# Causal attention of two heads at a time on half of TensorE's rows, a second home for transposed probabilities, and rotary swaps by DMA

## The chip, the cores and the metric

One core of a Trainium2 chip runs the whole program. The metric is the device time of one execution in microseconds; three executions of the kernel before took 1204.21, 1206.99 and 1207.85 us (median 1206.99).

## The reference, cut to what matters

Two transformer blocks run one after the other on a sequence of 512 tokens with 1024 features, in float32. Block 1 projects its input once and uses the pieces for two kinds of attention, eight heads of 64 features each:

```python
def forgetting_attention(q, k, v, f_logit):          # causal, eight heads
    cum = jnp.cumsum(jax.nn.log_sigmoid(f_logit), axis=1)
    s = einsum('bhqd,bhkd->bhqk', qb, kh) * scale
    s = s + cb[..., None] - cum[:, :, None, :]        # gate bias
    s = where(causal, s, -inf); p = softmax(s)
    return einsum('bhqk,bhkd->bhqd', p, vh)

def rope(x, positions):                               # queries and keys of the banded heads
    x1, x2 = x[..., :half], x[..., half:]
    return concatenate([x1 * cos - x2 * sin, x2 * cos + x1 * sin])

def sliding_window_sink_attention(q, k, v, sinks):    # window 128, a sink per head, two kv heads
    ...

oa = forgetting_attention(qa, ka, va, fa + b_fgate) * silu(za)
ob = sliding_window_sink_attention(rope(qb), rope(kb), vb, sinks) * silu(zb)
x = x + gate * rms_norm(concatenate([oa, ob]) @ w_out, g_post)
```

Block 2 (convolution, differential attention, cross-attention to a memory) follows and takes most of the time. The change doesn't touch it.

## The kernel before, in words

Every matrix product in float32 is made of three passes of a rounded type: each operand is split into a high part (ScalarE copies it into the rounded type) and a low part (VectorE subtracts the high part from the original), and TensorE adds high times low, low times high and high times high into the same bank (`three`, L459 to L461). Weights come in chunks of 128 columns by DMA into `raw`, ScalarE writes `wh` (L1083), VectorE `wl` (L1739).

The order of the work is written out by hand, engine by engine, and semaphores tie the engines together. Around the change, block 1's attention is a loop over steps `n`: 32 causal units (`FOX`: eight heads with four tiles of 128 queries; a unit is one head and one tile, its score row is 128 to 512 keys wide) and then 16 banded units. What TensorE does in step `n` is: transpose the probabilities of unit `n - 2` (`unit_turn`, L664), multiply a few pieces of the projections still to come (`pieces`; `FILLED[n]` says how many are done by then, 30 pieces of three matmuls for eight causal steps), multiply a finished head's probabilities by its values (`values_causal`), and compute the scores of unit `n` (`unit_scores`). The other engines run the same loop: VectorE takes the row maximum (`row_max`, L1897), ScalarE the exponential with its sum (`exp_unit`, L1283), VectorE divides by the sum (`normalise`, L1912), TensorE transposes, ScalarE copies the transpose's high part (`pth`, L1300), VectorE its low part (`ptl`, L1927). Tables such as `EVEN`, `ODD`, `SPLIT_V`, `SPLIT_O`, `MIX` and `ROTATE` say in which step a head's queries are split, values split, outputs mixed with their gate, and queries rotated.

A causal head has 64 features, so its scores contract over 64 rows. Before, TensorE uses all 128 rows for it: `qz` holds a chunk of two heads once for each head with the other head's rows zeroed, and each unit is three matmuls of 128 rows, a fourth that adds the gate bias (`sel` times `negcum`, 16-bit words in three parts on 72 rows, L629), and a mask on the diagonal (L630):

```python
three(o, (qz[:, side, 0, q_], qz[:, side, 1, q_]), (kp[c % 2][:, 0, 0:w], kp[c % 2][:, 1, 0:w]), True, False)
pe.matmul(o, sel[:, h, :], negcum[:, 0:w], start=False, stop=True)
```

There is one buffer for the transposed probabilities of a causal head (`pth`, `ptl`), so a head's copies wait for the values of the head before it. The rotation of the banded keys (`kb`) and of the four chunks of queries (`qb`) swaps the halves of each head by a float32 matmul with a signed permutation (`rotate`, L682); VectorE multiplies the raw rows by the cosine (`rope_cos`, L1962), the swapped rows by the sine (L1967) and adds (L1969). GpSimd computes the angles until 131 us and has nothing to do after that until block 1's output is there. Block 2's differential scores (L792 to L799) and the banded scores (L654) already run as pairs of 64-row matmuls, one head on rows 0 to 63, the other on rows 64 to 127.

## Time and profile before

| | |
|---|---|
| median of three runs | 1206.99 us |
| the profiled execution, its own time | 1206.12 us |
| its span, first to last instruction | 1204.0 us |
| busy, TensorE / VectorE / ScalarE / GpSimd | 1168.8 / 856.5 / 593.5 / 56.3 us |
| mean granted TensorE clock | 0.994 of full speed |
| block 1's causal steps | about 126 to 260 us |
| block 1's banded steps | about 260 to 330 us |

Matmuls overlap in the records, so a matmul's length is not what it costs: the distance from its start to the start of the next one is. A row of the timeline gives the start, the length, the engine, the line, the operation, the tiles (out first), the shapes and the count; what stands in brackets is idle time before it and what ended that.

### The profile page before, as it was taken

The page shows a single profiled execution, that of the slowest core. Times are in us where ns is not written, and L with a number is a line of the kernel's source. Part 1 is how long each engine was busy: PE and PEld are TensorE (multiplying, and loading weights), DVE is VectorE, ACT ScalarE, POOL GpSimd, SP SyncE. Part 2 cuts the span into 40 slices and gives each one's busy share as a digit, 9 for nine tenths or more (in the row PEclk, how much of TensorE's full clock was granted, in tenths as well). Part 3 has the DMA queues.
Part 4 walks back from the last instruction along what each step waited for, and adds up shares of the span by engine and source line. Part 5 has one row for each costly group of instructions (what it writes and reads, how often), then busy time and mean ns, then how long its engine had stood idle before and what let it go on. Part 6 is the DMA issues. An engine that isn't in the chain of part 4 may idle for free.

```text
span 1204.0 us, 17168 instructions
## 1 busy us (share of the span) xinstructions
PE 1168.8 (97%) x6522; PEld 983.5 (82%) x6522; DVE 856.5 (71%) x1423; ACT 593.5 (49%) x1071; POOL 56.3 (5%) x54
## 2 busy tenths in 40 slices
PE   5999999999899999999999999999999999999998
PEld 5899788886699897777777777888888888788898
DVE  5788676767957335789888895899779686863351
ACT  6654355445556446665766655322665313642230
POOL 3019300000000000000000000000000000000000
PEclk9899999999999999999999999999999999999999
DMA  9957221210155421222212224232321433223221
GB/s 363 377 189 246 73 69 53 71 53 19 35 178 182 149 87 38 88 71 88 70 36 88 70 71 165 81 105 88 104 71 54 140 105 102 91 88 105 89 90 49
DMA packets 35537, 129.18 MB, mean 107 GB/s; under 512 B 3968, under 2 KB 6272, under 8 KB 34944
## 3 DMA queue, kind: packets, MB, share of 16 engines
q1 hardware_dynamic: 32560, 112.74, 28.6%
q0 software_dynamic: 2608, 15.05, 3.4%
q8 instruction: 52, 0.85, 0.3%
q10 hardware_dynamic: 288, 0.31, 0.1%
q14 instruction: 29, 0.24, 0.1%
HBM read 121.78 MB, written 6.29 MB: 106 GB/s over the span
## 4 chain that ended last, share of the span: by engine, by line
PE 83%; DVE 9%; ACT 3%; DMA 3%; issue 2%; DVEq 0%; SPq 0%; ACTq 0%
PE bank L459 25%; PE bank L461 25%; PE bank L460 25%; PE bank L525 2%; DMA raw<-in_chunks 2%; DVE wl L1739 2%; PE bank L664 2%; PE bank L792 1%; ACT wh L1083 1%; DVE ca L2182 1%; DMA memx<-in_mem 0%; DVE ptl L1927 0%; ACT prob L1289 0%; DVE stat L1903 0%; PE bank L629 0%
## 5 line engine op out<-in xcount | busy, mean ns | idle before, releaser
L459 PE MATMUL bank<-hl,wh 128*128 128x512 f32 x880 | 360.7, 410 | 0.9 <-DVE u L2196 0.9
L461 PE MATMUL bank<-hh,wh 128*128 128x512 f32 x880 | 344.9, 392 | 0.0
L460 PE MATMUL bank<-hh,wl 128*128 128x512 f32 x880 | 343.6, 390 | 0.0
L1083 ACT ACTIVATE wh<-raw 128x1024 fp32r<-128x1024 f32 x185 | 191.3, 1056 | 193.2 <-PE bank L461 178.1
L1739 DVE TENSOR_TENSOR wl<-raw,wh 128x1024 fp32r<-128x1024 f32 x185 | 224.0, 1235 | 71.9 <-ACT wh L1083 71.2
L459 PEld LDWEIGHTS bank<-hl,wh 128*128 128x128 f32 x880 | 166.0, 189 | 38.7 <-issue 6.0
L461 PEld LDWEIGHTS bank<-hh,wh 128*128 128x128 f32 x880 | 165.4, 188 | 36.1
L460 PEld LDWEIGHTS bank<-hh,wl 128*128 128x128 f32 x880 | 166.2, 189 | 34.9 <-issue 4.3
L2182 DVE SCALAR_TENSOR_TENSOR ca<-u,vt,ca 128x512 f32<-128x512 f32 x232 | 157.9, 745 | 0.0
L459 PE MATMUL bank<-wl,hh 128*128 128x256 f32 (+1 forms) x352 | 100.5, 285 | 1.9 <-DVE cumt L1828 1.2
L460 PE MATMUL bank<-wh,hl 128*128 128x256 f32 (+1 forms) x352 | 99.3, 282 | 0.0
L461 PE MATMUL bank<-wh,hh 128*128 128x256 f32 (+1 forms) x352 | 99.3, 282 | 0.0
L460 PE MATMUL bank<-oh,wl 128*128 128x512 f32 (+1 forms) x256 | 94.2, 368 | 0.0
L461 PE MATMUL bank<-oh,wh 128*128 128x512 f32 (+1 forms) x256 | 94.1, 367 | 0.0
L1300 ACT ACTIVATE pth<-bank 128x384 fp32r<-128x384 f32 (+2 forms) x88 | 41.4, 470 | 78.8 <-PE bank L664 76.8
L459 PE MATMUL bank<-ol,wh 128*128 128x512 f32 x192 | 75.5, 393 | 0.0
L459 PEld LDWEIGHTS bank<-wl,hh 128*128 128x128 f32 x352 | 67.5, 192 | 3.0 <-issue 2.9
L460 PEld LDWEIGHTS bank<-wh,hl 128*128 128x128 f32 x352 | 67.5, 192 | 0.5 <-issue 0.5
L461 PEld LDWEIGHTS bank<-wh,hh 128*128 128x128 f32 x352 | 67.5, 192 | 0.0
L1927 DVE TENSOR_TENSOR ptl<-bank,pth 128x384 fp32r<-128x384 f32 (+2 forms) x88 | 46.5, 529 | 17.3 <-ACT pth L1300 16.8
L1525 ACT ACTIVATE prob<-bank,stat 128x128 f32<-128x128 f32 (+3 forms) x64 | 33.1, 523 | 49.2 <-DVE stat L2223 48.5
L459 PE MATMUL bank<-wl,oh 128*128 128x256 f32 x192 | 55.7, 290 | 1.0 <-DVE ytok L2059 0.7
(318 smaller groups left out, 1830.8 us busy)
## 6 DMA issues: line engine op xcount, KB each, us to landing
raw<-in_chunks SPq DMA_DIRECT2D x193, 512.0 KB, 3.7
ada_a<-in_chunks SPq DMA_DIRECT2D x8, 512.0 KB, 13.0
ada_b<-in_chunks SPq DMA_DIRECT2D x8, 512.0 KB, 13.0
x<-in_x POOLq DMA_DIRECT2D x4, 512.0 KB, 10.8
mem_scratch<-kvm POOLq DMA_DIRECT2D x1, 2048.0 KB, 8.2
x<-in_x POOLq DMA_DIRECT2D x1, 2048.0 KB, 8.0
x_scratch<-x POOLq DMA_DIRECT2D x1, 2048.0 KB, 6.7
kvm<-mem_scratch POOLq DMA_DIRECT2D x1, 2048.0 KB, 9.2
```

The costliest lines, as they stand in the source:

```text
L459: pe.matmul(o, a[0], b[1], start=start, stop=False, **kw)
L460: pe.matmul(o, a[1], b[0], start=False, stop=False, **kw)
L461: return pe.matmul(o, a[0], b[0], start=False, stop=stop, **kw)
L525: ins = pe.matmul(ps[bank][:, 0:n], ones_[:], x_, start=i == 0, stop=i == len(squares) - 1)
L664: ins = pe.transpose(ps[b][:, n * P:n * P + P], blk, ident[:])
L792: pe.matmul(outs[u_, m], qd[j % 2][half, q, q_], kd[half, j % 2, k, 0:w], start=n == 0, stop=False)
L1083: act.activation(wh[:, SLOT[nxt]], raw[:, RAW_SLOT[nxt]], ACT.Copy).then_inc(s.w_hi, 1)
L1300: act.activation(dst, view, ACT.Copy).then_inc(s.pt_hi, 1)
L1525: banks.empty(act.activation(prob[:, u_ % 2 if m == 0 else 2, 0:w], ps[banks.where[key][0]][:, 0:w], ACT.Exp, bias=stat[:, 0, col:col + 1] ...
L1739: dve.tensor_tensor(wl[:, w], raw[:, RAW_SLOT[nxt]], wh[:, w].bitcast(F32), ALU.subtract)\
L1927: banks.empty(dve.tensor_tensor(dst, view, hi.bitcast(F32), ALU.subtract), pt_key(u_))
L2182: ins = dve.scalar_tensor_tensor(dst, src, w, dst, ALU.mult, ALU.add)
```

## The change

- The two heads of a chunk are scored together. The zeroed copies `qz` go; the chunk is split once (`qd`, all 128 rows), and each pass is issued for rows 0 to 63 and rows 64 to 127, into two banks. Tiles 0 and 1 of both heads are one group, tile 2 of both one, tile 3 of both one: scores are issued in steps 0, 4 and 6 of eight, not in every step. A unit's number now counts head within tile (`causal`), and units 0 and 1 of a pair share banks with units 2 and 3 (`scores_at`).
- The gate bias is a 64-row matmul in the rounded float32 type: `negcum` keeps two parts (high, low) of the cumulated logarithms, once for each half of the rows; `sel` picks the head's two rows.
- Odd heads' transposed probabilities go to `oh[:, 4:8]` and `ol[:, 4:8]`, even ones stay in `pth` and `ptl` (`pt_of`); three score buffers `prob` instead of two.
- The rotation matmuls go. GpSimd issues four DMAs for each rotation that write the swapped rows into `rs`; ScalarE folds the sign into the sine; VectorE's sine product and addition move to the step after, behind the row maxima.
- The product of `gate` and `gp` moves from ahead of the loop to behind the first maxima; a few steps of splits, values and mixes move by one or two.

```diff
-FILLED = [15 * (n + 1) // 4 for n in range(FOX)]
+FILLED = [15 * (n // 2) // 2 + (8 if n % 2 else 3) - n % 2 * (n // 2 % 2 == 0) for n in range(FOX)]
-EVEN = {7: 1, 15: 2, 23: 3}
-ODD = {9: 1, 17: 2, 25: 3}
+FOX_Q = {6: 1, 12: 2, 19: 3}
-SPLIT_O = {11: 0, 19: 1, 27: 2, 35: 3, 40: 4, 44: 5, 48: 6, 51: 7}
-MIX = {4 * h + 6: h for h in range(8)}
+SPLIT_O = {12: 0, 20: 1, 28: 2, 36: 3, 40: 4, 44: 5, 48: 6, 51: 7}
+FOX_VALUES = {8 * (h // 2) + 8 + 2 * (h % 2): h for h in range(8)}
+MIX = {n + 1: h for n, h in FOX_VALUES.items()}
...
+def causal(u_):
+    c, r = divmod(u_, 8)
+    return 2 * c + r % 2, r // 2
+def scores_at(u_):
+    tt = causal(u_)[1]
+    return (P if tt == 1 else 0), P * (tt + 1)
...
+        pt_of = ((pth[:], ptl[:]), (oh[:, 4:8, :], ol[:, 4:8, :]))
...
-                three(o, (qz[:, side, 0, q_], qz[:, side, 1, q_]), (kp[c % 2][:, 0, 0:w], kp[c % 2][:, 1, 0:w]), True, False)
-                pe.matmul(o, sel[:, h, :], negcum[:, 0:w], start=False, stop=True)
+                tiles = (0, 1) if r == 0 else (r // 2,)
+                for side in range(2):
+                    banks.open(pe, 2 + side, ("S", u_ + side))
+                for n, tt in enumerate(tiles):
+                    at, w = scores_at(u_ + 2 * n)
+                    for q, k in ((0, 1), (1, 0), (0, 0)):
+                        for side in range(2):
+                            half = slice(HD * side, HD * side + HD)
+                            pe.matmul(ps[2 + side][:, at:at + w], qd[c % 2][half, q, q_], kp[c % 2][half, k, 0:w],
...
+                    for side in range(2):
+                        pe.matmul(ps[2 + side][:, at:at + w], sel[half, c, :], negcum[half, 0:w], start=False, stop=True,
...
-            def rotate(key):
-                banks.close(pe.matmul(ps[4][:], rot[:], qf[:, 0, :], start=True, stop=True), ("rot",) + key)
...
+            for n in sorted(ROTATE):
+                banks.wait_empty(pool, ROTATE[n])
+                for at in range(0, P, HD // 2):
+                    other = at ^ (HD // 2)
+                    pool.dma_start(rs[at:at + HD // 2, :], qf[other:other + HD // 2, 0, :]).then_inc(s.swapped, 16)
...
-            then(dve.memset(negcum[64:P, :], 0.0))
...
-                banks.empty(dve.tensor_tensor(rs, ps[4][:], sin[:], ALU.mult), ("rot",) + key)
-                banks.wait_empty(dve, ("rot",) + key)
+                dve.wait_ge(s.swapped, 64 * turned[0])
+                then(dve.tensor_tensor(rs, rs, sin[:], ALU.mult))
...
-                if 1 <= n <= FOX:
-                    row_max(n - 1)
+                if n < UNITS and n % 2:
+                    for u_ in range(n - 1, n + 3 if n <= FOX and n % 8 == 1 else n + 1):
+                        if n > FOX or n % 8 != 3:
+                            row_max(u_)
...
+                if n - 1 in ROTATE:
+                    rope_sin()
```

TensorE, the end of the first head's values and the score tiles behind them, before: the tile of 256 columns of the second head, all on 128 rows, and one transpose.

```order
L459 MATMUL bank<-ptl,vv 128x128
L460 MATMUL bank<-pth,vv 128x128
L461 MATMUL bank<-pth,vv 128x128
L459 MATMUL bank<-kp,qk 128x256 [waits emptied3]
L460 MATMUL bank<-kp,qk 128x256
L461 MATMUL bank<-kp,qk 128x256
L629 MATMUL bank<-negcum,sel 128x256
L630 MATMUL bank<-masks,ident_b 128x128
L664 MATMUL bank<-cst,prob 128x128 [waits emptied5,prob_ready]
```

After, the same place: both heads' tiles 0 and 1 of the next pair (the rows print 128 for the width of the result; a `kp,qk` row of x6 is three passes for two heads).

```order
L461 MATMUL bank<-ptl,vv 128x128
L462 MATMUL bank<-pth,vv 128x128
L463 MATMUL bank<-pth,vv 128x128
L635 MATMUL bank<-kp,qk 128x128 [waits emptied2,emptied3,emptied0,q_lo]
L635 MATMUL bank<-kp,qk 128x128 x5
L639 MATMUL bank<-negcum,sel 128x128 x2
L635 MATMUL bank<-kp,qk 128x256 x6
L639 MATMUL bank<-negcum,sel 128x256 x2
L644 MATMUL bank<-masks,ident_b 128x128 x4
L681 MATMUL bank<-cst,prob 128x128 [waits emptied6,prob_ready]
L681 MATMUL bank<-cst,prob 128x128 x3
```

Five matmuls for one tile of one head become twenty for four tiles of two heads, and the next three steps hold no scores; the maxima of four units now hang on this one group.

VectorE, causal step 28 and the rows around it, before (`stat` rows are maxima and reciprocals, `norms` is the swapped rows, `mx` a gated output, `kp` the rotated keys' low part):

```order
L1911 RECIPROCAL stat<-stat 128x1 [waits emptied2]
L1912 TENSOR_SCALAR prob<-prob,stat 128x384 [waits dve_step]
L1962 TENSOR_TENSOR qf<-qf,cos 128x512 [waits rope_out,q_lo,emptied1]
L1967 TENSOR_TENSOR norms<-bank,sin 128x512 [waits filled4,dve_step]
L1969 TENSOR_TENSOR qf<-qf,norms 128x512 [waits emptied4]
L1880 SCALAR_TENSOR_TENSOR ol<-mx,oh 128x512 [waits o_hi,emptied7]
L1897 TENSOR_REDUCE stat<-bank 128x1 [waits filled3]
L1927 TENSOR_TENSOR ptl<-bank,pth 128x3x128 [waits pt_hi]
L1911 RECIPROCAL stat<-stat 128x1 [waits emptied3]
L1912 TENSOR_SCALAR prob<-prob,stat 128x512 [waits dve_step]
L2026 TENSOR_TENSOR kp<-qf,kp 128x512 [waits q_hi]
L1739 TENSOR_TENSOR wl<-raw,wh 128x1024 [waits w_hi,filled0]
```

After:

```order
L1962 TENSOR_TENSOR mx<-bank,gj 64x512 [waits o_lo,emptied0,filled7]
L1969 TENSOR_TENSOR qf<-qf,cos 128x512 [waits rope_out,q_lo,emptied1]
L1879 TENSOR_TENSOR vv<-va,vv 128x512 [waits v_hi,dve_step]
L1977 TENSOR_TENSOR norms<-norms,sin 128x512 [waits swapped]
L1978 TENSOR_TENSOR qf<-qf,norms 128x512 [waits dve_step]
L1934 TENSOR_TENSOR ptl<-bank,pth 128x2x128 [waits pt_hi]
L1918 RECIPROCAL stat<-stat 128x1 [waits emptied3]
L1919 TENSOR_SCALAR prob<-prob,stat 128x256 [waits dve_step]
L2040 TENSOR_TENSOR kp<-qf,kp 128x512 [waits q_hi]
L1883 SCALAR_TENSOR_TENSOR ol<-mx,oh 128x512 [waits o_hi,emptied7]
L1753 TENSOR_TENSOR wl<-raw,wh 128x1024 [waits w_hi,filled0]
L1901 TENSOR_REDUCE stat<-bank 128x1 [waits filled2]
```

The sine product and the addition (reading `norms`) moved from the step before to the head of this one, and wait for `swapped`; the output's low part `ol` moved in too; the maximum that stood in the middle is gone to the step after, where two stand together.

VectorE in the banded stage, around the rotation of the third chunk of queries, before:

```order
L1927 TENSOR_TENSOR ptl<-bank,pth 128x384 [waits pt_hi]
L1967 TENSOR_TENSOR norms<-bank,sin 128x512 [waits filled4]
L1969 TENSOR_TENSOR qf<-qf,norms 128x512 [waits emptied4]
L1946 TENSOR_TENSOR mx<-bank,gzb 64x512 [waits o_lo,emptied1,filled7]
L1903 TENSOR_REDUCE stat<-bank 128x2 [waits filled2]
L1904 TENSOR_SCALAR stat<-stat,sc 128x2 [waits dve_step]
L1903 TENSOR_REDUCE stat<-bank 128x2 [waits filled3]
L1904 TENSOR_SCALAR stat<-stat,sc 128x2 [waits dve_step]
L1918 TENSOR_TENSOR stat<-stat,sc 128x2 [waits expd,emptied2]
```

After:

```order
L1934 TENSOR_TENSOR ptl<-bank,pth 128x384 [waits pt_hi]
L1953 TENSOR_TENSOR mx<-bank,gzb 64x512 [waits o_lo,emptied1,filled7]
L1907 TENSOR_REDUCE stat<-bank 128x2 [waits filled2]
L1908 TENSOR_SCALAR stat<-stat,sc 128x2 [waits dve_step]
L1907 TENSOR_REDUCE stat<-bank 128x2 [waits filled3]
L1908 TENSOR_SCALAR stat<-stat,sc 128x2 [waits dve_step]
L1977 TENSOR_TENSOR norms<-norms,sin 128x512 [waits swapped]
L1978 TENSOR_TENSOR qf<-qf,norms 128x512 [waits dve_step]
L1925 TENSOR_TENSOR stat<-stat,sc 128x2 [waits expd,emptied2]
```

The sine product and the addition moved from ahead of the gated output to behind both maxima, directly ahead of the first unit's normalising, and wait there for `swapped`.

## Rows read from the trace of the kernel before

**Rows 1.** Busy time by stretch: length, then each engine's; PEclk, DMA share, GB/s.

```profile
137.00:240.00 103.00, 103.00 (x550) 84.41 (x549) 69.51 (x141) 53.71 (x116) 0.00 (x0) 1.00 0.21 62
240.00:258.00 18.00, 18.00 (x100) 14.66 (x98) 13.87 (x28) 8.32 (x19) 0.00 (x0) 1.00 0.19 59
277.00:327.00 50.00, 44.76 (x291) 33.74 (x292) 44.94 (x111) 26.78 (x88) 0.00 (x0) 1.00 0.11 32
```

**Rows 2.** TensorE's timeline, four score tiles: start, length, line, names, count, idle.

```profile
132.88 0.33 PE L664 MATMUL bank<-cst,prob 128*128 128x128 f32 x1 [2.71 <-DVE prob L1912]
...
144.55 0.22 PE L459 MATMUL bank<-kp,qk 128*128 128x128 f32 x1
...
144.96 0.28 PE L664 MATMUL bank<-cst,prob 128*128 128x128 f32 x1
...
150.04 0.34 PE L459 MATMUL bank<-kp,qk 128*128 128x256 f32 x1
...
150.63 0.28 PE L664 MATMUL bank<-cst,prob 128*128 128x128 f32 x1
...
153.50 0.34 PE L459 MATMUL bank<-kp,qk 128*128 128x384 f32 x1
...
154.26 0.39 PE L664 MATMUL bank<-cst,prob 128*128 128x128 f32 x2
...
157.26 0.39 PE L459 MATMUL bank<-kp,qk 128*128 128x512 f32 x1
...
158.24 0.39 PE L664 MATMUL bank<-cst,prob 128*128 128x128 f32 x2
```

**Rows 3.** TensorE's timeline, block 2's scores, pairs of 64 rows.

```profile
445.97 0.39 PE L461 MATMUL bank<-hh,wh 128*128 128x512 f32 x1
446.29 0.96 PE L792 MATMUL bank<-kd,qk 64*128 64x128 f32 x12
...
447.57 0.48 PE L459 MATMUL bank<-hl,wh 128*128 128x512 f32 x1
...
459.70 1.49 PE L792 MATMUL bank<-kd,qk 64*128 64x384 f32 x12
461.03 0.56 PE L796 MATMUL bank<-dist,slopes 64*128 64x384 f16 x4
...
461.75 1.08 PE L525 MATMUL bank<-norms,blocks 128*128 128x512 f32 x2
```

**Rows 4.** The chain of waits, 88 to 140 us: start, length, what.

```profile
92.68 0.28 DVE negcum L1822
...
122.17 0.23 PE bank L460
```

**Rows 5.** TensorE's timeline around one rotation.

```profile
235.52 1.02 PE L682 MATMUL bank<-qf,rot 128*128 128x512 f32 x2
...
236.61 0.39 PE L460 MATMUL bank<-hh,wl 128*128 128x512 f32 x1
```

**Rows 6.** VectorE's timeline in the banded stage, around one rotation.

```profile
291.89 0.68 DVE L1967 TENSOR_TENSOR norms<-bank,sin 128x512 f32<-128x512 f32 x1
...
295.38 0.23 DVE L1904 TENSOR_SCALAR stat<-stat,sc 128x2 f32<-128x2 f32 x1
296.09 0.16 DVE L1918 TENSOR_TENSOR stat<-stat,sc 128x2 f32<-128x2 f32 x1 [0.48 <-ACT sc L1292]
```

**Rows 7.** GpSimd's timeline: two transfers issued one after the other.

```profile
79.31 1.06 POOL L1002 DMA_DIRECT2D wmask<-in_consts_b  x2
```

**Rows 8.** Issues of transfers: queue, count, KB each, us to landing.

```profile
dist<-in_consts_h POOLq DMA_DIRECT2D x1, 128.0 KB, 13.9
wmask<-in_consts_b POOLq DMA_DIRECT2D x2, 64.0 KB, 3.3
...
rot<-in_consts POOLq DMA_DIRECT2D x1, 64.0 KB, 4.2
```

**Rows 9.** ScalarE's timeline: the raw copy that the third rotation waits for.

```profile
289.01 0.61 ACT L1231 ACTIVATE qf<-bank 128x512 f32<-128x512 f32 x1
```

More of the change, by code:

```diff
@@ L142 @@
     "mem_in": "memory loaded", "x_in": "x loaded", "bcast_in": "vectors loaded on every partition",
-    "rot_in": "rotation's permutation loaded", "wmask_in": "banded masks of two tiles loaded", "sel_in": "rows that pick a head's bias loaded",
-    "zeroed": "the other head's rows of the queries cleared", "x_again": "x loaded for the residual",
+    "swapped": "halves of heads swapped for the rotation", "wmask_in": "banded masks of two tiles loaded", "sel_in": "rows that pick a head's bias loaded",
+    "first_expd": "exponentials of the first tiles of a pair of heads", "x_again": "x loaded for the residual",
     "kvm_out": "memory's keys and values stored", "kvm_in": "and loaded again",
@@ L154 @@
     "cum_dve": "forget gates' logits, then their cumulated logarithms", "cum_act": "ScalarE's steps between",
-    "cum_hi": "first part of the negated cumulated logarithms", "cum_done": "all three", "angle_step": "GpSimd's steps to them", "rope_in": "reduced angles",
+    "cum_hi": "first part of the negated cumulated logarithms", "cum_done": "both", "angle_step": "GpSimd's steps to them", "rope_in": "reduced angles",
     "rope_out": "sine, cosine", "roped": "rotated keys and queries", "k_hi": "block 1's keys: hi", "q_hi": "queries and keys: hi", "q_lo": "lo",
@@ L247, in packed_vectors @@
         vt[:, at:at + count] = a.reshape(count, P).T
-    for part in range(3):
+    for part in range(4):
         vt[32 * part:32 * part + 8, FBIAS] = np.asarray(inputs["b_fgate"])[0]
+    vt[:, TURN] = np.where(np.arange(P) % HD < HD // 2, -1.0, 1.0)
     taps = np.asarray(inputs["conv_dw_2"])[0].reshape(TAPS, C, P)
@@ L277, in packed_chunks @@
             a = np.zeros((D, P), np.float32)
-            for part in range(3):
+            for part in range(4):
                 a[:, 32 * part:32 * part + 8] = w_in[:, 1536:1544]
@@ L1255, in _ @@
             banks.wait_empty(act, ("qa", 0))
-            act.wait_ge(s.zeroed, 1)
-            for side in range(2):
-                split_q(side, qf[:, 0, :], None)
+            split_q(0)
             act.wait_ge(s.kvm_out, 16)
@@ L1748, in _ @@
             dve.memset(eps5, 1e-5).then_inc(s.eps_done, 1)
-            for side in range(2):
-                ins = dve.memset(qz[HD * (1 - side):HD * (1 - side) + HD, side, :, :].bitcast(F32), 0.0)
-            ins.then_inc(s.zeroed, 1)
             dve.wait_ge(s.rows_in, 16)
@@ L1850, in key_lo @@
                                               ALU.subtract), key)
[L1852 to L1853 removed]
+            split_q(0, 1)
             banks.wait_full(dve, ("va", 0, 1))
@@ L1869, in _ @@
                 banks.empty(dve.tensor_tensor(gate[:, cols], ps[5 + k][:], bgate[:, cols], ALU.add), ("gate", k))
-            for k in range(2):
-                banks.wait_empty(dve, ("gate", k))
-            then(dve.tensor_tensor(gate[:], gate[:], gp[:], ALU.mult))
             def split_v(n, src):
```

230 lines of the change are left out of this document (112 added, 118 removed).

## The prediction

> **What bounds the kernel now.** I read the busy table by stretches first [rows 1]. From 137 to 258 us, the causal attention, TensorE is busy for the whole of every stretch at granted clock 1.00, while VectorE works 69.51 of 103 and 13.87 of 18 us: whatever TensorE no longer does there is time, until VectorE becomes the limit. In 277 to 327 us, the banded attention, the two are level (44.76 and 44.94 of 50): each waits for the other once per unit, so taking work from TensorE alone buys next to nothing. The reader is to keep the two apart. Then the timeline of TensorE, for what one head's four score tiles cost from the first matmul to the transposes behind them [rows 2], and for the 64-row pairs that block 2 already runs [rows 3]. Last the chain of waits around the start [rows 4], since the only gap of the stage is there: 2.71 us before the first transposes [rows 2].
>
> **Scores and biases (the main term).** Before, the tiles of 128, 256, 384 and 512 columns take 0.41, 0.59, 0.76 and 0.98 us [rows 2]: 2.74 a head, 5.48 for two. After, each pair of heads has three groups. The nearest rows are block 2's, of the same shape (three passes, a bias, a mask, two heads side by side), but in two groups [rows 3]. Tiles 0 and 1: 446.29 to 447.57, 1.28 us, and 0.09 on entering (0.32 from the matmul before, where a step of 512 columns takes 0.23 [rows 4]): 1.37. Tiles 2 and 3: 459.70 to 461.75, 2.05, and 0.09. The change runs these two apart, so one more entry and one more exit (0.09 each; the exit I take equal to the entry), and a slow first step: the six steps there take 1.33 where three of 0.18 (the 0.76 of [rows 2] less a mask, over four) and three of 0.23 would be 1.22, so 0.11. Together 2.05 + 0.09 + 0.18 + 0.11 = 2.43. A pair costs 3.80, saves 1.68, four pairs **6.7 us**. Bounds: if the wider bias words cost more than block 2's 16-bit ones, at most 0.06 in each of the narrow steps, hardly 0.5 in all; from above, the switches vanish (a rival below).
>
> The Trainium skill, TensorEngine Tiling (Array Packing), Theoretical Speedup, gives up to twofold for a contracted dimension of 64 or less; by it the pair would cost about 2.9 and the term would be 10. Rows 3 show less, and the sum goes by them.
>
> **Rotations.** One costs TensorE 0.86 us: from 235.52 to the second matmul behind it at 236.61, less the 0.23 of one step [rows 4, 5]. Five go. Two lie in the stretch where TensorE is the limit: **1.7 us**. Three lie in the banded stage; their 2.6 us go into TensorE's waits for VectorE and I count nothing for them.
>
> **Start.** The first memset of the gate logits (0.28) stands on the chain right before the operation that frees a bank for TensorE [rows 4]: it goes, **0.3 us**. The other small cuts (five gate-bias steps to two, eight half splits to four, zeroing) end long before VectorE's wait for the keys and are worth nothing there. Ahead of the first transposes VectorE now takes four maxima before the gate product, where one maximum stood behind it; I put these transposes some 0.4 later for it, but TensorE has by then done 1.4 us of scores where it had done 1.0 (0.41 and 0.59 [rows 2]). The gap stays near 2.7: nothing.
>
> **What VectorE asks back in the causal stage.** A piece of projection is three steps, 0.69. TensorE's steps 28 to 31 hold 15 pieces (10.4), ten transposes (about 1.0) and the groups of tiles 2 and 3 (2.4): 13.9 us. VectorE had 13.87 in the stretch that holds these steps [rows 1]. The change moves the sine product and addition of the rotated keys in from step 27 (2 x 0.68 [rows 6]): 15.3. Within step 28 it also waits three times for ScalarE in turn (key high part, gated output, weights), about 1.0. So VectorE is some 2.4 behind; the normalised rows that the next transposes need stood 0.7 to 0.9 ahead. I charge 1.5 here, in the gaps before the transposes of steps 30 and 32, and 0.2 at step 22, the next tightest: **+1.7**. Elsewhere four maxima and one exponential fit into a step of four pieces (2.8), with about 0.7 left; if that cover goes, each of the first tiles of pairs 2 to 4 costs as much as VectorE is late.
>
> The second home for transposed probabilities lifts the wait of a head's copies for the values of the head before; no gap of TensorE names that wait, so it is worth nothing. The value matmuls of even heads now have three pieces in front instead of four: 2.1 us for two copies of about 0.6 each, which covers them.
>
> **Swaps by transfer, banded stage.** Each is four transfers of 64 KB issued by GpSimd, 0.53 apart [rows 7]. The same size landed in 3.3 and 4.2 us after issue [rows 8]; I take these as the near bounds, 13.9 as the far one. The raw copy for the third query chunk ends at 289.62 [rows 9]; the last issue starts 1.6 later, so the data are there at 294.5 to 295.4. VectorE's sine product moved behind both maxima; with it gone from 291.89 these end at 294.3 instead of 295.6 [rows 6]. Product and addition take 1.4: 295.9 to 296.8, where normalising began at 296.09 after 0.48 of waiting [rows 6]. So -0.2 to +0.7, at two places (steps 39 and 43), and **+0.5** for both. What is queued behind that wait is the normalising, and TensorE's transposes behind that. The swaps of the keys and of the first two query chunks have a step and a half or more to land; they cost nothing. At the hand-over (steps 34 to 37) VectorE idles a little after its first copy and gets the old last-head product later: **+0.2**.
>
> **Sum.** -6.7 - 1.7 - 0.3 + 1.7 + 0.5 + 0.2 = **-6.3** against the profiled execution, 1206.12 (span 1204.0 and 2.1 around it): 1199.8. The median of the runs shown lies 0.87 above that execution, so **1200.7** is forecast. About 0.3%, 3.6 us, is what a measurement of this kernel can tell from no change.
>
> **Rivals.**
> - *VectorE takes it back.* With the pace up by some 5%, its lateness shows at every pair's first tiles and not only at steps 28 to 32. For it: 13.87 of 18 us in the last stretch [rows 1]. Against: 69.51 of 103 in the long one, and no TensorE gap there. Price: 1 us more at each of three pairs and in the hand-over, 4 in all: 1204.7, range 1202.5 to 1206.5. Chance 0.18.
> - *Late swaps, ending on the other side.* VectorE stands at the sine product with everything queued behind. With landing time L, by the times above, the two banded places cost L - 3.5 each; the keys and first chunk, with some 6 us until needed and 1 of slack behind, L - 5.4 each: 4L - 17.8. The gain (6.8 without my 0.5) is gone at L = 6.2 and the kernel measurably slower from 7.1; at 10 it is 1222. For it: the 13.9 [rows 8]. Against: the two rows of the same size, DMA only 0.11 busy in the banded stage [rows 1], and issues 0.53 apart without a gap [rows 7]. Chance 0.12, three quarters of it slower. The Trainium skill, SBUF — State Buffer, SBUF: two separate sides, says that transfers issued by GpSimd wait while VectorE holds the port they share. As a mechanism of this kernel that is four issues each held by one VectorE operation of 0.68 [rows 6], 2.7 us: L of 6.0 to 6.9, about level with before. Rows 7 give no sign of it, but the banded stage keeps VectorE busier.
> - *Switches hidden.* If entry and exit cost nothing and first steps overlap, the pair costs 5.48 / 2 and the four masks' half again, about 2.95: 10.1 in place of 6.7, 1197.3. Against: all of rows 3. Chance 0.07.
> - *The pairs don't run side by side.* Then the score term is a loss from the switches, and 1207 or so results. Against: twelve matmuls take six steps in rows 3. Chance 0.03.
>
> **How the numbers follow.** The forecast has 0.60, with 1197.0 to 1203.5 of its own (0.5 for wide biases, 1.5 for VectorE's lateness, 0.9 for landing). Measurably faster means below 1203.4: 0.53 of it, the 0.07 and half of the 0.18: 0.69. Within 0.3%: 0.07, 0.09, 0.03 and a quarter of late swaps, 0.03: 0.22. Slower: 0.09. The range 1196.5 to 1205.5 leaves out late swaps and the upper ends of the others.
>
> **What would show it.** Right: TensorE's groups of 1.4, 1.1 and 1.3 us for a pair; TensorE still full from 137 on but for gaps of about 1 us before transposes at steps 30 and 32; no landing of a swap over 4.5; the stage of 137 to 258 shorter by 6 to 7 us, the banded one by nothing. Wrong: VectorE waiting long on the swap, TensorE gaps before the transposes of each pair's first tiles, a granted clock below 1.00 after such a gap, or a banded stage that shrinks too, which would mean TensorE was its limit after all.

## The result, and the profile after

The changed kernel takes 1195.57 us (median of four executions, 1195.13 to 1197.44) where the kernel before took 1207.42 beside it (four, 1204.21 to 1208.90): ratio 0.9908, 95% interval 0.9885 to 0.9931. Later comparisons gave 0.9922 (0.9909 to 0.9934) and 0.9925 (0.9913 to 0.9938). The forecast was 1200.7 with a range down to 1196.5: right in its sign, too small by 5.1 us, 0.9 below the range. The profiled execution took 1197.44 (span 1195.7), 8.68 less than the profiled one of before, 1206.12.

The page's busy line of the changed kernel: TensorE works 9.7 us less than before (1168.8), in a span 8.3 shorter, and stays at 97%.

```profile
PE 1159.1 (97%) x6507; PEld 974.6 (82%) x6512; DVE 845.1 (71%) x1413; ACT 590.0 (49%) x1068; POOL 64.8 (5%) x73
```

Busy time by stretch, changed kernel: causal stage (from the first transposes to about the first banded masks), banded stage (to the first transposes of projected rows), block 2 up to its own first transposes, and 3.7 us behind these. Columns as in [rows 1].

```profile
132.05:255.06 123.01, 121.45 (x689) 98.57 (x691) 80.25 (x169) 61.37 (x137) 6.16 (x12) 0.99 0.24 71
255.06:364.24 109.18, 102.03 (x763) 89.44 (x766) 81.05 (x180) 57.94 (x158) 4.85 (x9) 1.00 0.28 88
364.24:694.70 330.46, 327.37 (x1850) 266.07 (x1850) 245.79 (x459) 203.75 (x372) 0.54 (x1) 1.00 0.25 83
694.70:698.40 3.70, 3.63 (x10) 2.87 (x11) 3.70 (x7) 1.02 (x4) 0.00 (x0) 0.54 0.39 125
```

The same stretches of before:

```profile
132.88:262.81 129.93, 129.93 (x702) 107.15 (x702) 86.95 (x176) 65.06 (x142) 0.00 (x0) 0.99 0.20 58
262.81:373.86 111.05, 104.87 (x776) 90.73 (x776) 80.80 (x179) 57.79 (x158) 0.85 (x1) 1.00 0.26 86
373.86:704.40 330.54, 327.41 (x1850) 266.05 (x1850) 245.95 (x459) 203.61 (x372) 0.54 (x1) 1.00 0.26 83
704.40:708.10 3.70, 3.68 (x20) 3.28 (x21) 3.70 (x6) 1.03 (x5) 0.00 (x0) 1.00 0.41 114
```

Read them in pairs. The causal stage is 6.9 shorter, and TensorE, which had no gap there, now has some (121.45 of 123.01). The banded stage shrinks too, which the forecast said it would not. Block 2 is the same to 0.1 us until its first transposes; then the clock column differs, 0.54 against 1.00 (more on that below).

One record is missing just ahead of 255.06 (the first of the two banded masks, 0.28 us), as in some of the later traces. From here on the causal stage ends at the first banded score matmul instead, which every trace has; it stands 0.65 us behind the first mask, from which the expectations below still count where the record is there. All lengths are differences of starts in TensorE's timeline, the rest up to the end of the last matmul:

| us | first transposes at | causal | banded | of it up to the scores of step 36, and behind | the rest |
|---|---|---|---|---|---|
| before | 132.88 | 130.58 h | 110.40 | 20.54, 89.87 | 826.8 |
| changed, first profile | 132.05 | 123.38 h | 108.81 | 20.34, 88.47 | 828.1 h |
| changed, after_again | 132.63 | 123.59 h | 108.85 | 20.35, 88.49 | 828.1 h |
| changed, after_third | 131.70 | 121.95 | 108.85 | 20.34, 88.51 | 828.1 h |

An h marks a stage that holds a stretch of 3.4 us at a granted clock of 0.5. Such a stretch costs the causal stage 1.4 to 1.6 us (after_third against the two above it; before against memset_after below, 1.62), so h is to be compared with h: causal 7.0 to 7.2 shorter (7.0 without, from 128.96 to 121.95), banded 1.6.

**The groups of a pair of heads**, TensorE's timeline of the changed kernel; [rows 2] and [rows 3] answer to them.

```profile
141.34 0.39 PE L463 MATMUL bank<-hh,wh 128*128 128x512 f32 x1
141.66 0.79 PE L635 MATMUL bank<-kp,qk 64*128 64x384 f32 x6
142.28 0.34 PE L639 MATMUL bank<-negcum,sel 64*128 64x384 f32 x2
142.56 0.29 PE L644 MATMUL bank<-masks,ident_b 128*128 128x128 bf16 x2
142.68 0.39 PE L681 MATMUL bank<-cst,prob 128*128 128x128 f32 x2
...
148.16 0.97 PE L635 MATMUL bank<-kp,qk 64*128 64x512 f32 x6
148.96 0.40 PE L639 MATMUL bank<-negcum,sel 64*128 64x512 f32 x2
149.29 0.28 PE L644 MATMUL bank<-masks,ident_b 128*128 128x128 bf16 x2
149.41 0.28 PE L681 MATMUL bank<-cst,prob 128*128 128x128 f32 x1
...
157.66 0.55 PE L635 MATMUL bank<-kp,qk 64*128 64x128 f32 x6
...
159.01 0.61 PE L681 MATMUL bank<-cst,prob 128*128 128x128 f32 x4
```

Start to transposes: 1.02 for tile 2, 1.25 for tile 3, 1.35 for tiles 0 and 1; with 0.09 on entering each (0.32 from the matmul before, a step being 0.23) that makes 3.89 a pair, where 3.80 was forecast.

**The swaps**, issues of transfers between 225 and 320 us of the changed kernel, and GpSimd's row for one swap; [rows 7] and [rows 8] answer to them.

```profile
norms<-qf POOLq DMA_DIRECT2D x20, 64.0 KB, 1.9
```

```profile
282.57 2.02 POOL L1046 DMA_DIRECT2D norms<-qf  x4 [31.16 <-ACT qf L1244]
```

They land in 1.9 us, below the 3.3 and 4.2 I had as near bounds, and VectorE never waits for one. The Trainium skill (SBUF — State Buffer, SBUF: two separate sides) has transfers issued by GpSimd wait while an operation of VectorE in a two-port mode holds the port that they share. With VectorE busy for 42.4 of 45 us (270 to 315) the issues here still stand 0.5 apart, so these rows give no sign of it; whether any of VectorE's operations in that stretch is of the kind that holds the port, no run here shows.

**VectorE** behind that swap in the changed kernel, to be laid beside [rows 6]:

```profile
286.56 0.23 DVE L1908 TENSOR_SCALAR stat<-stat,sc 128x2 f32<-128x2 f32 x1
286.69 0.68 DVE L1977 TENSOR_TENSOR norms<-norms,sin 128x512 f32<-128x512 f32 x1
287.41 0.69 DVE L1978 TENSOR_TENSOR qf<-qf,norms 128x512 f32<-128x512 f32 x1
288.02 0.15 DVE L1925 TENSOR_TENSOR stat<-stat,sc 128x2 f32<-128x2 f32 x1
```

The 0.48 of waiting ahead of the sum is gone: the product fills it. TensorE's largest gaps of the two stages are now these, all before transposes, that is, for a normalised row of VectorE: step 30 in the causal stage (another, 0.62, is at step 15), steps 36, 42 and 46 in the banded one.

```profile
239.42 0.44 PE L681 MATMUL bank<-cst,prob 128*128 128x128 f32 x2 [0.86 <-DVE prob L1919]
...
273.25 0.66 PE L681 MATMUL bank<-cst,prob 128*128 128x128 f32 x4 [1.27 <-DVE prob L1929]
...
297.00 0.55 PE L681 MATMUL bank<-cst,prob 128*128 128x128 f32 x3 [0.99 <-DVE prob L1929]
...
312.83 0.55 PE L681 MATMUL bank<-cst,prob 128*128 128x128 f32 x3 [1.57 <-DVE prob L1929]
```

Before, the three of the banded stage were there too; only the one at step 36 has grown.

```profile
281.72 0.66 PE L664 MATMUL bank<-cst,prob 128*128 128x128 f32 x4 [0.81 <-DVE prob L1922]
...
305.58 0.55 PE L664 MATMUL bank<-cst,prob 128*128 128x128 f32 x3 [0.99 <-DVE prob L1922]
...
322.46 0.55 PE L664 MATMUL bank<-cst,prob 128*128 128x128 f32 x3 [1.55 <-DVE prob L1922]
```

### The profile page after: what moved, and what is told of

Its sections match the earlier page's. It is cut to its first block, busy times and chain, and to the rows that moved or that the text cites. A ratio compares the mean times of both kernels' runs of the same rounds, so it can differ in the third digit from the quotient of the medians.

```text
span 1195.7 us, 17148 instructions
## 1 busy us (share of the span) xinstructions
PE 1159.1 (97%) x6507; PEld 974.6 (82%) x6512; DVE 845.1 (71%) x1413; ACT 590.0 (49%) x1068; POOL 64.8 (5%) x73
## 4 chain that ended last, share of the span: by engine, by line
PE 86%; DVE 7%; ACT 3%; issue 2%; DMA 2%; DVEq 0%; SPq 0%; ACTq 0%
PE bank L461 26%; PE bank L463 26%; PE bank L462 26%; PE bank L527 2%; PE bank L681 2%; PE bank L801 1%; DMA raw<-in_chunks 1%; DVE wl L1753 1%; PE bank L635 1%; ACT wh L1096 1%; DVE stat L1907 1%; DVE ptl L1934 1%; DMA memx<-in_mem 0%; PE bank L808 0%; ACT qf L1158 0%
## 5 line engine op out<-in xcount | busy, mean ns | idle before, releaser
L462 PEld LDWEIGHTS bank<-oh,wl 128*128 128x128 f32 x256 | 49.6, 194 | 8.0 <-issue 0.5
L463 PEld LDWEIGHTS bank<-oh,wh 128*128 128x128 f32 x256 | 49.5, 193 | 7.5
## 6 DMA issues: line engine op xcount, KB each, us to landing
x<-in_x POOLq DMA_DIRECT2D x4, 512.0 KB, 10.8
```

What stands on the lines that cost most here:

```text
L462: pe.matmul(o, a[1], b[0], start=False, stop=False, **kw)
L463: return pe.matmul(o, a[0], b[0], start=False, stop=stop, **kw)
```

## Experiments

All kernels are the changed one with an edit, but for memset_after, and after_again and after_third, which have none. Before, beside them: 1204.76 (first four), 1205.72 (after_again, sines_mixed, masks_between, memset_after), 1205.57 (after_third, sines_mixed_2, sines_four, act_norm). Medians are over four to ten executions, the stages from one profile of each.

| run | median us | ratio to before, 95% | causal | banded | up to step 36, behind | the rest |
|---|---|---|---|---|---|---|
| rot_pe_late | 1199.12 | 0.9950 (0.9937 to 0.9962) | 124.09 h | 110.41 | 21.21, 89.19 | 826.7 |
| rot_pe_early | 1199.36 | 0.9952 (0.9940 to 0.9963) | 124.10 h | 110.48 | 19.88, 90.59 | 826.8 |
| swap_early | 1198.31 | 0.9949 (0.9933 to 0.9965) | 121.32 | 111.98 h | 19.29, 92.69 h | 826.8 |
| halves_in_turn | 1197.54 | 0.9933 (0.9921 to 0.9945) | 122.08 | 108.80 | 20.35, 88.45 | 828.1 h |
| masks_between | 1209.34 | 1.0031 (1.0019 to 1.0043) | 134.01 | 108.83 | 20.35, 88.48 | 828.1 h |
| memset_after | 1205.04 | 0.9997 (0.9986 to 1.0008) | 128.96 | 110.41 | 20.53, 89.88 | 826.8 |
| after_again | 1195.51 | 0.9922 (0.9909 to 0.9934) | 123.59 h | 108.85 | 20.35, 88.49 | 828.1 h |
| after_third | 1197.15 | 0.9925 (0.9913 to 0.9938) | 121.95 | 108.85 | 20.34, 88.51 | 828.1 h |
| sines_mixed | 1192.53 | 0.9896 (0.9883 to 0.9910) | 121.32 | 107.78 | 19.29, 88.48 | 826.8 |
| sines_mixed_2 | 1192.80 | 0.9892 (0.9878 to 0.9905) | 121.34 | 107.80 | 19.30, 88.50 | 826.8 |
| sines_four | 1196.12 | 0.9917 (0.9904 to 0.9930) | 122.88 h | 108.84 | 19.30, 89.54 | 828.1 h |
| act_norm | 1195.83 | 0.9917 (0.9904 to 0.9930) | 121.34 | 109.69 | 19.62, 90.07 | 828.1 h |

### Why the banded stage shrank: a square of two edits

The change took the rotations off TensorE and put the sine product behind the maxima. Each can be undone alone.

rot_pe_late, the matmuls back in place of the transfers, the product late (the edit in part):

```diff
+                if n in ROTATE:
+                    rotate(ROTATE[n])
...
-                dve.wait_ge(s.swapped, 64 * turned[0])
-                then(dve.tensor_tensor(rs, rs, sin[:], ALU.mult))
+                banks.wait_full(dve, ("rot",) + key)
+                banks.empty(dve.tensor_tensor(rs, ps[4][:], sin[:], ALU.mult), ("rot",) + key)
```

> The changed kernel with its five rotations back on TensorE as one permutation matmul each (0.86 us in the trace of before), while VectorE's sine product stays where the change put it, behind the maxima of the next step. The question is why the stage from the first banded masks to the first transposes of the projected rows fell from 111.06 to 109.14 us, where I had counted the three rotations in it at nothing. Theory 'order': VectorE sets that stage, and the product behind the maxima fills the time in which it waited for exponentials (0.48 at a time) and copies of ScalarE (0.39). Then the stage stays within 0.5 of 109.1, the causal stage (first transposes to first banded masks, 123.05) grows by the two rotations in it, 1.7, and the time is 1.7 above the changed kernel's 1195.6: 1197.3. Theory 'TensorE': the three rotations, 2.6 us, are what went. Then the banded stage is 111.7, the causal one 124.8, and the time 1199.9.

swap_early, the transfers kept, the product ahead of the maxima; rot_pe_early has both edits:

```diff
-                if n - 1 in ROTATE:
-                    rope_sin()
...
-                if n in ROTATE and n <= FOX + 1:
-                    rope_cos(ROTATE[n], SPLITS_DONE[n])
+                if n in ROTATE:
+                    if n <= FOX + 1:
+                        rope_cos(ROTATE[n], SPLITS_DONE[n])
+                    rope_sin()
```

> The changed kernel, halves still swapped by transfers, with the sine product and the addition back where they stood before: right behind the cosine product, ahead of the next maxima. Theory 'order': the banded stage returns to 111 (+1.9) at least, and more where VectorE now waits for a transfer: landing took 1.9 us at the median and the cosine product covers 0.7 of it, so up to 1.2 at each of three places, 111 to 114.5; time 1197.5 to 1201. Theory 'TensorE': the rotations are still off TensorE, so the stage stays at 109.1, plus the same waits for transfers at most, 109.1 to 112.7; time 1195.6 to 1199.2. What tells the two apart if they overlap: by 'order' the waits of 0.48 before the first normalising of a step come back in VectorE's timeline at the two later places, by 'TensorE' TensorE's gaps before transposes stay as they are.

> The changed kernel with both put back: rotations as matmuls on TensorE, sine product ahead of the maxima, as before the change; scores and biases stay in pairs. It closes the square of the two other runs. Theory 'order': banded stage 111.1, as before the change (the matmuls fit into TensorE's gaps), causal stage 124.8, time 1199.2. Theory 'TensorE': banded stage 111.1 to 111.7, causal 124.8, time 1199.2 to 1199.9. The two differ not here but in the two runs beside it: by 'order' this run and the one with late products and rotations on TensorE are 1.9 apart, by 'TensorE' they are equal.

With the matmuls back the stage is what it was before, 110.4, whichever way the product stands: for the sum "order" falls, and taking the rotations off TensorE is what gave the 1.6. It is less than "TensorE" had: counted from the masks, rot_pe_late has 111.1 where that theory had 111.7 and "order" 109.1, and its causal stage grew by 0.5 to 0.7 where both had 1.7. The two halves of the stage tell more than their sum. In the first (one rotation, step 34), late costs 1.33 with matmuls (21.21 against 19.88) and 1.06 with transfers. In the second (steps 38 and 42), late gains 1.40 with matmuls. The two effects cancel, which is why the order seemed worth nothing. The sign set for "order" came too: in swap_early VectorE's waits of 0.48 before the first normalising are back at these two steps. Off TensorE gains 0.86 in the first half and 0.72 in the second with late products: 1.58 of the 2.58 that three rotations cost. What else the change does (before against rot_pe_early) gives 0.66 in the first half and takes 0.72 in the second, near nothing in the sum; no run takes that apart.

How a rotation reaches the end of the stage: VectorE's timeline of rot_pe_late, at the maxima of the three steps with a rotation.

```profile
270.01 0.69 DVE L1915 TENSOR_REDUCE stat<-bank 128x2 f32<-128x512 f32 x1 [1.83 <-PE bank L673]
...
287.38 0.69 DVE L1915 TENSOR_REDUCE stat<-bank 128x2 f32<-128x512 f32 x1 [0.32 <-PE bank L673]
...
302.91 0.69 DVE L1915 TENSOR_REDUCE stat<-bank 128x2 f32<-128x512 f32 x1 [0.20 <-PE bank L673]
```

VectorE waits for TensorE's scores, which stand behind the rotation (for the second row, TensorE's is at 284.18, `bank<-qf,rot`). In the changed kernel the first of these waits is 0.97, 0.86 less, and the other two are not there. Together that is 1.38 of the 1.58. The maxima are the head of the chain to the next transposes, so a delay there moves these too.

In swap_early the one transfer that VectorE did wait for shows what the late place is good for. VectorE, step 38, and TensorE's gap behind it:

```profile
282.61 0.69 DVE L1977 TENSOR_TENSOR norms<-norms,sin 128x512 f32<-128x512 f32 x1 [1.50 <-DMA norms<-qf]
283.34 0.69 DVE L1978 TENSOR_TENSOR qf<-qf,norms 128x512 f32<-128x512 f32 x1
283.95 0.68 DVE L1953 TENSOR_TENSOR mx<-bank,gzb 64x512 f32<-64x512 f32 x1
```

```profile
284.77 0.55 PE L461 MATMUL bank<-ptl,vv 128*128 128x256 f32 x1 [3.35 <-DVE mx L1953]
```

The gated output `mx` frees the bank for the next head's values; behind the product, it let TensorE stand for 3.35, and a stretch at a clock of 0.54 followed (284.2 to 287.6). Single executions of this kernel lie between 1196.94 and 1202.03, so its median says little.

### A better order

sines_mixed takes the early place where it gained and the late one where it gained:

```diff
+EARLY = (27, 29, 34)
...
-                if n - 1 in ROTATE:
+                if n - 1 in ROTATE and n - 1 not in EARLY:
                     rope_sin()
...
+                if n in EARLY:
+                    rope_sin()
```

> The changed kernel with the sine product and addition back at once behind the cosine product for the keys and the first two query chunks (steps 27, 29, 34), and behind the next maxima for the last two chunks, as in the change. Where all five stood early, VectorE waited for a transfer only once, 1.5 us at step 38, and TensorE then stood 3.4; the gap of 0.86 before the transposes of step 30 and the one of 1.27 at step 36 were gone. Theory 'VectorE's turn' (which of the two products comes first decides what TensorE waits for at that place): causal stage 0.8 shorter than the changed kernel's beside it, banded stage 0.6 to 1.2 shorter, time 1.4 to 2.0 below it. Rival 'moved on' (the lateness shows at the next transposes instead): causal stage 0.8 shorter, banded stage the same, time 0.3 to 0.8 below it.

1192.53 against 1195.51 beside it: 3.0 faster than the change, 13.2 than before. The causal stage is 0.6 shorter than after_third's and the banded one 1.1; its parts are the best of both columns, 19.29 and 88.48. The gaps at steps 30 and 36 are gone and none came in their place, so "VectorE's turn" holds. The last 1.3 lies in block 2, which has no stretch at half clock in either profile of this kernel.

> The kernel with three early sine products again, as the measure for the two beside it on this chip and for the clock: banded stage 108.4 within 0.1, causal stage 120.7 without a stretch at a clock of 0.5 and 122.3 with one; median 1191.5 to 1193.5, 0.989 to 0.990 of before.

It came out as expected, in stages and time (after_third beside it: 1197.15).

sines_four has `EARLY = (27, 29, 34, 42)`:

> As the kernel with three early sine products, with the last query chunk's (step 42) early too; only step 38's stays behind the maxima. With all five early VectorE waited 1.5 us for the transfer at step 38, and at step 42 not at all, but it had been held up just before. Theory 'landing decides' (steps 38 and 42 stand alike: raw copy, issue and landing take 1.5 us longer than VectorE takes to get there): VectorE now waits about 1.5 at step 42, TensorE behind it, banded stage 108.4 plus 0.5 to 2.5, time 1193 to 1195. Rival: no wait, 0.3 to 0.8 shorter, 1191.7 to 1192.2.

The stage grew by 1.05 as "landing decides" had it, but for another reason (the time, 1196.12, is above that theory's range; the profile holds two stretches at half clock where those of sines_mixed hold none). VectorE did not wait for the transfer at step 42; TensorE waited for `mx`, which now stood behind the product:

```profile
299.94 0.36 PE L462 MATMUL bank<-ptl,vv 128*128 128x256 f32 x1 [1.28 <-DVE mx L1954]
```

So at step 42 it is the place ahead of `mx` that costs, without any wait for the landing. At step 38 the place and the wait of 1.50 were not taken apart.

act_norm takes work off VectorE on top of sines_mixed (ScalarE's part of the edit):

```diff
+                if FOX + 2 <= n <= UNITS and n % 2 == 0:
+                    act.wait_ge(s.inverted, (n - FOX) // 2)
...
+                        ins = act.activation(p, p, ACT.Copy, scale=stat[:, 2, col + i:col + i + 1])
+                    ins.then_inc(s.prob_ready, 1)
```

> The kernel with three early and two late sine products (1192.5, banded stage 108.4 us with gaps of 5.4 on TensorE), and in the banded stage the odd units' two multiplications by the reciprocal sums, 0.62 us of VectorE each time, eight times, moved to ScalarE, which is busy for about half of that stage; VectorE keeps the sums and reciprocals and does them first in its step. Theory 'VectorE is the bound there': 5 us fewer on it shorten TensorE's gaps, and the stage falls by 2 to 4.5: 104 to 106.5, time 1188 to 1190.5. Rival 'the loop is the bound' (maxima, exponentials, normalising, transposes, copies, each waiting for the last, whoever does them): a hop more from VectorE to ScalarE and back makes it no shorter: 108.4 to 111, time 1192.5 to 1195.

VectorE works 4.5 us less in the banded stage (76.5 against 81.0), and the stage is 1.9 longer than sines_mixed's. Its waits between 262 and 318 us (us in all, times, longest):

```profile
ACT prob L1308 <- DVE stat L1916: 11.2, 7, 2.2
DVE ptl L1950 <- ACT pth L1319: 10.8, 8, 5.3
ACT prob L1363 <- DVE stat L1924: 6.5, 6, 1.5
```

ScalarE stands for the reciprocals (6.5), VectorE for ScalarE's copies (10.8; 5.3 in sines_mixed). So VectorE's busy time alone isn't the bound, high as it is (42.4 of 45 us in the changed kernel, 270 to 315); the stage came out as the rival, the loop through the engines, had it.

### Do the pairs run side by side?

halves_in_turn issues one head's four matmuls, then the other's:

```diff
-                    for q, k in ((0, 1), (1, 0), (0, 0)):
-                        for side in range(2):
...
+                    for side in range(2):
+                        half = slice(HD * side, HD * side + HD)
+                        for q, k in ((0, 1), (1, 0), (0, 0)):
```

> The changed kernel with the same 64-row matmuls of scores and biases, but in another order within a tile: all four of one head, then all four of the other, so that neighbours use the same half of TensorE's rows and can't run side by side. Theory 'side by side' (the one my term of -6.7 rests on): a pair of heads, 3.8 us by my estimate, costs about what it did before, 5.5, and the causal stage goes from 123.05 to some 129.7 us, less what VectorE's two gaps of 0.6 and 0.9 in it give back: 128.2 to 129.7; time 1201 to 1202.5. Rival 'fewer switches': what the change saved is gaps between groups and between heads, and the order within a tile makes no difference: causal stage 123.1 to 124, time 1195.6 to 1196.5.

The causal stage is 122.08, the changed kernel's 121.95. That looks like "fewer switches", but TensorE's timeline says otherwise: six passes still take 0.63, and the biases of both heads stand together behind them.

```profile
140.56 0.80 PE L635 MATMUL bank<-kp,qk 64*128 64x384 f32 x6
141.19 0.34 PE L637 MATMUL bank<-negcum,sel 64*128 64x384 f32 x2
141.46 0.28 PE L642 MATMUL bank<-masks,ident_b 128*128 128x128 bf16 x2
```

So the edit had not taken the overlap away. masks_between does, with a matmul on all rows between the heads:

```diff
-                    for q, k in ((0, 1), (1, 0), (0, 0)):
-                        for side in range(2):
...
+                    for side in range(2):
+                        half = slice(HD * side, HD * side + HD)
+                        for q, k in ((0, 1), (1, 0), (0, 0)):
...
                         pe.matmul(ps[2 + side][:, at:at + w], sel[half, c, :], negcum[half, 0:w], start=False, stop=True,
...
-                for n, tt in enumerate(tiles):
-                    at, w = scores_at(u_ + 2 * n)
-                    for side in range(2):
                         ins = pe.matmul(ps[2 + side][:, at + w - P:at + w], ident_b[:], masks[:, 1, :], start=False, stop=True,
```

> The changed kernel with its score matmuls head by head within a tile, and the causal mask of that head, a matmul on all 128 rows, directly behind them, so that it stands between the two heads. With heads in turn but no mask between them the matmuls of the two still started 13 to 17 ns apart and the stage was no longer. Theory 'side by side' (TensorE starts the other half's matmuls although four of the first stand ahead of them, and that overlap is the saving): with the mask between they can't, each step of 64 rows by the tile's width counts twice, 4 x (0.11 + 0.12 + 0.17 + 0.23) = 2.5 us more for a pair of heads, 10 for four, plus switches: causal stage 10 to 12 us longer than the changed kernel's beside it, less up to 1.5 from its gaps; time 8.5 to 12 above it, slower than before. Rival 'order only': no more than 1 us longer.

```profile
140.59 0.80 PE L635 MATMUL bank<-kp,qk 64*128 64x384 f32 x3
141.22 0.34 PE L637 MATMUL bank<-negcum,sel 64*128 64x384 f32 x1
141.49 0.23 PE L639 MATMUL bank<-masks,ident_b 128*128 128x128 bf16 x1
```

Three passes of one head take 0.63, as long as six of two heads above. The causal stage grows by 12.1 us and the time by 13.8 (a little more than expected), so that the kernel is slower than before: "side by side" holds. The Trainium skill (TensorEngine Tiling (Array Packing), Theoretical Speedup) promises up to twofold; the passes agree (0.63 for three, 0.62 to 0.63 for six), while the masks and the entries don't halve.

### The start, and the clock

memset_after is the kernel before with one memset behind the step that TensorE waits for:

```diff
-            then(dve.memset(negcum[64:P, :], 0.0))
...
-            dve.memset(l, 1.0).then_inc(s.cum_dve, 1)
+            then(dve.memset(l, 1.0))
+            dve.memset(negcum[64:P, :], 0.0).then_inc(s.cum_dve, 1)
```

> The kernel before the change with one memset moved: the rows of negcum that stay zero are cleared behind VectorE's first step on the gates' logits and not ahead of it. The change dropped this memset, 0.28 us on the chain, and I had counted 0.3 for it; TensorE's gap of 1.19 before the products that wait for that step was gone in the changed kernel, and the first gate product came 0.87 earlier. Theory 'memset': the gap shrinks by 0.3 to about 0.9, the gate product comes at 122.2 instead of 122.5, and the remaining 0.6 differs from one execution to the next (VectorE's two splits ahead took 2.77 us before and 2.35 after, the same instructions). Rival 'something else that the change does' (eight times fewer bytes of small constants, 128 rows in place of 72): the gap stays over 1.0.

The gap shrank from 1.19 to 0.81, as "memset" had it, but the first gate product came at 121.35, 1.1 earlier than before where 0.3 was expected. And in after_again, without any memset, the gap is 1.39 (and none over 0.3 in the first profile of the same kernel):

```profile
93.58 0.35 PE L461 MATMUL bank<-wl,hh 128*128 128x256 f32 x1 [1.39 <-DVE cumt L1836]
```

Executions differ by more here than the term is worth; single profiles can't settle it.

> The changed kernel itself once more, beside the others on one chip. In its first profile TensorE's granted clock stood at 0.5 from 131.8 to 135.2 us and from 695.0 to 698.4, right behind gaps of 2.3 and 2.2 us before transposes; in the profile of before the same gap of 2.2 us in block 2 was followed by a clock of 1.00. If such a stretch follows its gap only in some executions, then the profile shows the gaps again within 0.1 and the stretches at other places, or not at all, and the five times lie in groups about 1.5 us apart (half of 3.4, less what TensorE would have waited). If it is tied to this order of work, both stretches come back at the same places. The median: 0.991 of before, some 1195 to 1196.5.

> The changed kernel a third time. In both its profiles, and in two of kernels that change nothing behind 255 us, TensorE's clock fell to 0.5 for 3.4 us behind the gap of 2.2 us before block 2's first transposes; in six profiles of the others, with the same gap, it didn't. If that follows the kernel, it falls again at 695 to 697 us, and the part from the first transposes of projected rows to the last matmul takes 828.1 us; if it is chance, it takes 826.8 in about half of such profiles. Causal stage 121.4 without such a stretch and 123.0 with it, banded 109.2 to 109.5, median 1195 to 1196.5.

The gaps of the two stages and of block 2 came again within 0.1, and the times lie in groups: in after_third 1195.1 and 1195.6, then 1196.8 to 1197.7. The stretch behind the first transposes at 132 us came in two of the changed kernel's three profiles, the one in block 2 in all three. Its rows, first in the changed kernel, then before:

```profile
694.77 0.33 PE L681 MATMUL bank<-cst,prob 128*128 128x128 f32 x1 [2.18 <-DVE prob L2260]
694.86 0.68 PE L461 MATMUL bank<-hl,wh 128*128 128x512 f32 x1
```

```profile
704.42 0.33 PE L664 MATMUL bank<-cst,prob 128*128 128x128 f32 x1 [2.17 <-DVE prob L2248]
704.50 0.47 PE L459 MATMUL bank<-hl,wh 128*128 128x512 f32 x1
```

The same gap, behind the same 330 us of work. In one kernel TensorE then runs at the lower of its two levels (1.2 of 2.4 GHz), a step in 0.43 instead of 0.23, in the other not; it costs 1.3 us (828.1 against 826.8). Whether it comes seems to follow the kernel (last section).

## Why the forecast was too small

- **Scores and biases, -6.7: right.** A pair costs 3.89 where 3.80 stood: 6.4 by the groups. By the stage, without half clock, 7.0 shorter plus 1.5 of new gaps less 1.7 for rotations: 6.8. The two agree, since the stage begins behind the first pair's first tiles, and ahead of it the change does 1.4 us of scores (both heads) where before did 1.0. masks_between shows that the overlap carries the saving.
- **Rotations in the causal stage -1.7, and VectorE asks back +1.7: right in sum.** The gaps are 0.86 at step 30, forecast there, and 0.62 at step 15, where I had named steps 22 and 32; 1.48 in all. (In the working, 10.4, 1.0 and 2.4 make 13.8, not 13.9; nothing hangs on it.) sines_mixed shows the first to be the late product: early, the gap is gone. With the matmuls back (rot_pe_late) it is gone too, and the stage only 0.5 to 0.7 longer: most of what the two rotations gave, VectorE took back.
- **Start, -0.3: not settled.** The first transposes come at 132.88 and 132.00 without the change, at 132.05, 132.63 and 131.70 with it.
- **The gap before the first transposes, "stays near 2.7": nearly**, 2.26 in all three; the 0.4 us more of scores ahead of it would make it 2.3.
- **Banded stage: the step that failed.** "Three lie in the banded stage; their 2.6 us go into TensorE's waits for VectorE and I count nothing for them." They gave 1.6. The reading behind it, "the two are level ... each waits for the other once per unit, so taking work from TensorE alone buys next to nothing", took equal busy times for slack. TensorE's gaps of before lay ahead of transposes, banded scores and once (0.40) values; the rotations stood elsewhere, on the way from transposes to the scores that VectorE's maxima wait for. Here both engines are on one loop, and taking the rotations off it counted for 61% of what they cost TensorE.
- **Swaps by transfer, +0.5: wrong.** The landing took 1.9, not 3.3 to 4.2, and the product in its late place fills a wait of VectorE. Its price is paid at step 34, 1.06, which I had put at nothing. The hand-over, +0.2, was not measured by itself. With the failed step this makes -1.6 in place of +0.7: 2.3 of the 5.1.
- **The rest lies between executions, and it is as large.** Between the profiles, the start and the causal stage each gave 0.5 more than forecast, block 2 took 1.3 back, and the time outside the span fell by 0.4, which is near nothing in the sum. The other 2.7 come from the step from the profiled execution to the median: I had placed the median 0.9 above it; after the change it lies 1.9 below. The profiled execution, 1197.44, would have stood in the range. The profiles differ by 8.68, the medians beside them by 11.85; the other two comparisons gave 10.2 and 8.4. The profiled one holds two stretches of half clock, 1.3 and some 1.5. That the others lack one is likely (mean granted clock 0.993 against 0.994, 0.994 and 0.996), but they have no profile.
- **Rivals.** None held as a whole. "VectorE takes it back" showed at two places of the causal stage and no more. "Late swaps" needs L over 6.2; it was 1.9. "Switches hidden" came out near in time, 1197.3, but the groups refute it. The sign that I gave for being wrong was the one that came: "a banded stage that shrinks too".

## What to carry to other kernels

Where two engines are equally busy and each waits for the other, don't count work taken off one as nothing: find whether it stands between the two waits, on the loop, and charge it there. Undo the two halves of an edit apart and read the effect place by place; a moved operation gained 1.4 at two places together and lost 1.3 at a third, and the sum said that it did nothing. An experiment that is to take an overlap away needs a row that shows it gone: changing the order of issue did not do it.

## What was not expected of the hardware

- 64-row matmuls on opposite halves run side by side even when the kernel issues four of one half ahead of those of the other: 0.63 for six in either order of issue. A matmul on all 128 rows between them ends it (0.63 for three).
- Transfers of 64 KB between parts of SBUF landed in 1.9 us (the median of 20), those from the constants in memory in 3.3 and 4.2 [rows 8].
- The half-clock stretch behind block 2's gap of 2.2 us seems to follow the program: it is in all seven profiles with 828.1 in the tables (the changed kernel three times, halves_in_turn, masks_between, sines_four, act_norm) and in none of the seven with 826.7 or 826.8. Only the changed kernel and sines_mixed were profiled more than once, three times and twice, so chance is not ruled out: three of the changed kernel's sixteen executions have a mean granted clock of 0.996, that of profiles with no stretch in either place, and none of them has a profile. sines_mixed and sines_four differ by the place of two VectorE operations 390 us earlier. What decides it stays open; the stretch behind the first transposes, after a gap of 2.3, came and went within one kernel.
